# Slots of the key pages, and the places of the state decode, the head norms and the bias split, in a hybrid decoder layer

## The diff under test

The key and value pages ring through slots 6, 7, 10, 11, 0, 1 in place of 6, 7, 0, 1, 2, 3, and block 4 of w_in, the states, w_ple and the first expert's loads change slots to match. The decode of the states is woven with block 6, in halves, ahead of the softmax's place in the list; its decay moves to ScalarE (`states_f`), and one fused VectorE instruction per head replaces three wide ones per token. The recurrence's heads are squared with their sampled columns and normed one by one. GpSimd's bias split becomes casts on ScalarE and subtractions on VectorE among the value pages, and its loads are issued then; GpSimd takes the sampled columns of one multiplication (`silu_s`).

```diff
-    BLOCK_SLOT = [0, 2, 4, 8, 10, 4, 8]
+    BLOCK_SLOT = [0, 2, 4, 8, 2, 4, 8]
-    PAGE_SLOTS = (6, 7, 0, 1, 2, 3)
+    PAGE_SLOTS = (6, 7, 10, 11, 0, 1)
-        states = ring[:, 10:12, :]...
+        states = ring[:, 2:4, :]...
...
-        for m in range(4):
-            work(QUARTER, "block", 6, m)
+        HALVES = [(QUARTER / 2, "block", 6, m, k) for m in range(4) for k in range(2)]
+        for p, b in zip("aabababb", (0, 2, 0, 4, 2, 6, 4, 6)):
+            if p == "a":
+                work(0.0, "states", b)
+                work(0.0, "states", b + 1)
+            work(2.0 if p == "a" else 2.6, f"hgd_{p}", b)
+            work(*HALVES.pop(0))
         work(0.0, "w_out", 0)
...
         for h in range(HH):
             for p, cost in zip("aebcd", (2.0, 4.0, 3.0, 5.0, 4.0)):
                 work(cost, f"hg_{p}", h)
+                if p == "e" and h == HH - 1:
+                    for c in range(HH - 2):
+                        work(0.5, "head_norm", c)
...
-        for p, b in zip("aabababb", (0, 2, 0, 4, 2, 6, 4, 6)):
-            work(2.0 if p == "a" else 3.0, f"hgd_{p}", b)
-            if (p, b) == ("a", 2):
-                work(0.0, "hg_sq", HH - 1)
+        work(0.5, "head_norm", HH - 2)
         for j in range(NCHUNK):
             PAGES.append((T_V + 2.6 * j, 1.2, "seq_v", j))
+            if j in (2, 4, 7):
+                PAGES.append((T_V + 2.6 * j + 1.0, 0.0, "bias", j // 3 if j != 4 else 1))
...
             load_w_in(2)
+            pages(cache_k, 0, 2, CPG * 2)
+            pages(cache_k, 0, 3, CPG * 3)
             load_w_in(3)
-            load_w_in(4)
-            for c in range(2, NS):
-                pages(cache_k, 0, c, CPG * c, (S("pt_mm"), 4 * (PAGE_SLOTS[c] // 2) + 4))
+            for c in range(4, NS):
+                pages(cache_k, 0, c, CPG * c, (S("pt_mm"), 4))
...
+            def states_f(b):            # ScalarE
+                if b == 0:
+                    act.wait_ge(S("st_in"), 16)
+                for h in range(HH):
+                    f = A(states[:, b, h, :], states[:, b, h, :], ACT.Copy, scale=proj[:, HF + h, T + b:T + b + 1])
+                f.then_inc(S("st_f"), 1)
...
             def hgd_a(b0):              # VectorE
                 for b in (b0, b0 + 1):
                     dve.wait_ge(S("vb_mm"), b + 1)
-                    TT(t, bank[6 + b % 2]..., kb, M).then_inc(S("vb_used"), 1)
-                    d(TT(states[:, b, :, :], states[:, b, :, :], fb, M))
-                    TT(states[:, b, :, :], states[:, b, :, :], t, SU).then_inc(S("st_new"), 1)
+                    dve.wait_ge(S("st_f"), b + 1)
+                    for h in range(HH):
+                        last = STT(states[:, b, h, :], bank[6 + b % 2][:, h * P:(h + 1) * P], k_new_T[:, h, b:b + 1],
+                                   states[:, b, h, :], M, AD)
+                    last.then_inc(S("st_new"), 1)
...
             def hg_b(h):                # TensorE
                 if h == 0:
+                    pe.wait_ge(S("st_new"), B)
...
+            def head_norm(h):           # TensorE
+                pe.wait_ge(S("hg_sq"), h + 1)
+                pe.wait_ge(S("hs_ev"), 4 + h)
+                mm(bank[3][:, 0:NT], ones[:, :], sq4[1][:, h, :], start=True, stop=True).then_inc(S("hs_mm"), 1)
...
-            norm_a(1)
+            head_norm(HH - 1)
...
-            split_bias(32, 32)          # GpSimd
-            split_bias(64, 64)
-            g(gp.tensor_tensor(b_up_rows[64:128, :], ..., ALU.subtract))
...
+            def bias(k):                # ScalarE
+                act.wait_ge(*((S("bup_in"), 48) if k == 0 else (S("dve_stage"), AT[f"bias_{k - 1}"])))
+                if k == 0:
+                    A(b_up_parts[32:64, :], b_up_rows[32:64, :], ACT.Copy)
+                r = slice(96 if k == 2 else 64, P)
+                A(b_up_parts[r, :], b_up_rows[r, :], ACT.Copy).then_inc(S("bias_cast"), 1)
```

More of the change, by code:

```diff
@@ L167, in hybrid_layer_kernel @@
         STAGES = {
-            "pool_stage": ["const_a", "const_b", "const_c", "const_d", "new_rows", "bup_ok", "codes_ok"],
+            "pool_stage": ["const_a", "const_b", "const_c", "const_d", "new_rows", "silu_s", "codes_ok"],
             "pe_stage": ["g_ready", "ff_mm", "qnat_mm", "lfn_mm", "snew_mm", "st_o", "lgT_mm", "lg_mm", "rk_mm", "tot_mm"],
             "act_stage": ["lb_exp", "ff_exp", "ff_ln", "c8_ok", "snew_ok", "hf_sig", "f_ok", "knew_ok", "st_o_ev", "lgT_ok", "gT_ok"],
-            "dve_stage": ["lb_in", "ff_na", "ff_w", "lf_one", "lfT_ok", "q_nat", "lf_nat",
+            "dve_stage": ["lb_in", "ff_na", "ff_w", "lf_one", "lfT_ok", "q_nat", "lf_nat", "bias_0", "bias_1",
                           "stz_zero", "tot_ok", "list_ok", "moe_done"],
@@ L209, in hybrid_layer_kernel @@
         rep_rows = rstd[:, 0:256]
-        states = ring[:, 10:12, :].rearrange("p a (b h v) -> p (a b) h v", h=HH, v=P)
+        states = ring[:, 2:4, :].rearrange("p a (b h v) -> p (a b) h v", h=HH, v=P)
         k_rows, v_rows = rows[:, :, 0:512], rows[:, :, 512:1024]
@@ L229, in hybrid_layer_kernel @@
         rs4 = (arena_at(3712 + 4 * NT, 4 * NT).rearrange("p (c t) -> p c t", c=4), proj[:, HQ:HQ + 4, :])
-        NORM_BANKS = ((3, 2, 4, 3), (0, 1, 5, 6))
+        NORM_BANKS = ((3, 2, 4, 3), (3, 3, 3, 3))
         OUT_BANKS = ((2, 4), (0, 1))
@@ L273, in hybrid_layer_kernel @@
         order_no = small[:, 112:113]
+        minus_one = small[:, 113:114]
         rest = tuple(arena_at(512 * i, 512) for i in range(5))
@@ L282, in hybrid_layer_kernel @@
         b_down_sb = arena_at(6016, D)[0:E, :]
-        w_ple_sb = ring[:, 3, :].rearrange("p (c n) -> p c n", n=D)
-        p_rows = ring[:, 2, 0:3 * PLE].rearrange("p (i d) -> p i d", i=3)
+        w_ple_sb = ring[:, 11, :].rearrange("p (c n) -> p c n", n=D)
+        p_rows = ring[:, 10, 0:3 * PLE].rearrange("p (i d) -> p i d", i=3)
         p_T = hi_rows[:, :, :].rearrange("p a b -> p (a b)")[:, 0:2 * NT].rearrange("p (c t) -> p c t", c=2)
@@ L504, in _ @@
                 pages(cache_v, 32, (NCHUNK + j) % NS, CPG * j, (S("k_used"), NCHUNK - NS + j + 1))
+            sp.wait_ge(S("z_ok"), 1)
+            for j in range(3):
+                load(b_up_rows[E * (j + 1):E * (j + 2), :], b_up[0], "bup_in")
             with sp.Fori(1, NCHUNK // NS) as t:
@@ L531, in _ @@
                 expert(0, 0, True, s)
-            v_free(2)
-            v_free(3)
+            v_free(10)
+            v_free(11)
             load(p_rows[:, 0:2, :], p_prompt[0, 0].rearrange("(i p) d -> p i d", p=P), "wple_in")
@@ L536, in _ @@
             load(w_ple_sb, w_ple[0].rearrange("(c p) n -> p c n", p=P), "wple_in")
+            sp.wait_ge(S("st_out"), 16)
+            for s in (2, 3):
+                expert(0, 0, True, s)
             sp.wait_ge(S("fo_ev"), 1)
@@ L540, in _ @@
             load(b_down_sb, b_down[0], "wr_in")
-            sp.wait_ge(S("mix_ok"), 4)
-            for j in range(3):
-                load(b_up_rows[E * (j + 1):E * (j + 2), :], b_up[0], "bup_in")
             sp.wait_ge(S("h_mm"), KC)
@@ L547, in _ @@
                 expert(0, 0, True, s)
-            sp.wait_ge(S("st_out"), 16)
+            sp.wait_ge(S("pw_mm"), KC)
             for s in (10, 11):
-                expert(0, 0, True, s)
-            sp.wait_ge(S("pw_mm"), KC)
-            for s in (2, 3):
                 expert(0, 0, True, s)
@@ L593, in _ @@
             fill(eps, EPS)
+            fill(minus_one, -1.0)
             fill(ident[:, :], 0.0)
@@ L665, in _ @@
                 last.then_inc(S("k_mul"), 1)
[L667 to L672, removed]
-            split_bias(32, 32)
-            split_bias(64, 64)
[L675 to L679, removed]
+            gp.wait_ge(S("silu_sig"), 1)
+            gp.tensor_tensor(proj[:, HQ:HQ + 4, T:NT], proj[:, HQ:HQ + 4, T:NT], tmp4[:, :, T:NT], ALU.mult)\
+              .then_inc(S("pool_stage"), once("pool_stage", "silu_s"))
             gp.wait_ge(S("u_ready"), 2 * KC)
@@ L912, in hgd_a @@
                 if b0 == 0:
-                    pe.wait_ge(S("hg_ats"), HH)
-                    pe.wait_ge(S("hg_o_ev"), HH)
+                    pe.wait_ge(S("nat_ev"), 9)
+                    pe.wait_ge(S("fx_z"), FH)
+                    pe.wait_ge(S("fx_pt"), FH)
                 for b in (b0, b0 + 1):
                     if b >= 2:
-                        pe.wait_ge(S("vb_used"), b - 1)
+                        pe.wait_ge(S("st_new"), b - 1)
                     mm(bank[6 + b % 2][:, :], negsel[:, b, :], hi_rows[0:B, 2, :], start=True, stop=True)\
@@ L922, in hgd_b @@
                 if b0 == 0:
-                    pe.wait_ge(S("hg_S"), HH)
+                    pe.wait_ge(S("fx_o_ev"), FC)
+                    pe.wait_ge(S("pool_stage"), AT["silu_s"])
                 for b in (b0, b0 + 1):
@@ L936, in hg_b @@
                 if h == 0:
-                    pe.wait_ge(S("nat_ev"), 9)
-                    pe.wait_ge(S("fx_z"), FH)
-                    pe.wait_ge(S("fx_pt"), FH)
```

(83 more changed lines are left out.)

## The computation

```python
proj = rmsnorm(h) @ w_in            # HGRN2 q | f | i | gate, FoX q | k | v | forget
f_h = lb + (1 - lb) * sigmoid(hf);  k_h = 1 - f_h
# HGRN2, 4 heads, state 128x128 per head (and per sampled token):
#   S_t = diag(f_t) S_{t-1} + k_t v_t^T,  o_t = S_t^T q_t
o_h = head_rmsnorm(o_h, g_hg_out) * silu(hg)
# FoX, 8 heads of 64: softmax(q k / 8 + sums of log f) v
#   sampled tokens: over 16 cached pages of 128 rows each, and themselves
o_f = head_rmsnorm(o_f, g_fox_out)
h = h + concat(o_h, o_f) @ w_out
h = h + moe(rmsnorm(h))             # router, top 4 of 32 experts, clamped SwiGLU, b_up and b_down
h = h + sigmoid(h @ w_ple_gate) * (p @ w_ple)
y = rmsnorm(h)
```

## Baseline

| | |
|---|---|
| median of 3 runs | 1517.61 us (1514.83 to 1521.1) |
| the profiled execution | 1518.69 us, span 1516.9 us |
| TensorE matmul / weight load busy | 1293.9 us (85%) / 611.6 us (40%) |
| VectorE / ScalarE / GpSimd busy | 416.0 us / 227.6 us / 178.7 us |
| moved | 516.62 MB, mean 341 GB/s |
| first expert matmul on the chain of waits | 469.80 us |

### Profiler output for the unedited kernel

The page is one execution under the profiler, slowest core; times in us unless marked ns, Lnnn a source line. Parts: engine busy times, 40 slices in busy tenths (PEclk is TensorE's granted clock), DMA queues, the critical chain, the costliest instruction groups (busy, mean ns, idle before and its releaser), DMA issues.

```text
span 1516.9 us, 17993 instructions
## 1 busy us (share of the span) xinstructions
PE 1293.9 (85%) x6461; PEld 611.6 (40%) x6461; DVE 416.0 (27%) x786; ACT 227.6 (15%) x448; POOL 178.7 (12%) x172
## 2 busy tenths in 40 slices
PE   6996877767987999988988888889889888898787
PEld 3674554125663334333333333233333333333346
DVE  3365546226644112011110210121102101201223
ACT  2221423111121101101101101011011010110111
POOL 4389960004000000000000000000000000000000
PEclk9997887767697999999999999999999999999898
DMA  9397667992435899999999999999999999999940
GB/s 322 110 355 269 218 212 270 372 396 57 148 130 206 347 416 418 418 418 416 419 418 418 416 419 419 416 417 419 419 416 417 419 419 416 418 418 418 415 161 29
DMA packets 130777, 516.62 MB, mean 341 GB/s; under 512 B 13666, under 2 KB 18579, under 8 KB 96851
## 3 DMA queue, kind: packets, MB, share of 16 engines
q1 hardware_dynamic: 120914, 501.65, 83.2%
q10 hardware_dynamic: 9680, 13.94, 2.7%
q0 software_dynamic: 144, 0.52, 0.1%
HBM read 511.54 MB, written 4.53 MB: 340 GB/s over the span
## 4 chain that ended last, share of the span: by engine, by line
PE 34%; DMA 25%; SPq 23%; DVE 7%; issue 4%; ACT 3%; POOL 3%; ACTq 0%; DVEq 0%; POOLq 0%
DMA ring<-in_w_up_dram 23%; SPq L516 11%; SPq L520 9%; PE bank L1125 6%; PE bank L1156 6%; PE bank L731 4%; PE bank L1100 3%; POOL ring L664 3%; SPq L484 2%; PE bank L1228 2%; PE bank L999 2%; DVE arena L1636 1%; PE bank L927 1%; DMA ring<-in_cache_v_dram 1%; PE bank L698 1%
## 5 line engine op out<-in xcount | busy, mean ns | idle before, releaser
L1125 PE MATMUL bank<-ring,proj 128*64 128x512 f32 x2112 | 491.7, 599 | 78.4 <-DMA ring<-in_w_up_dram 76.8
L1125 PEld LDWEIGHTS bank<-ring,proj 128*64 128x64 f32 x2112 | 138.1, 136 | 425.4 <-DMA ring<-in_w_up_dram 221.2
L1156 PE MATMUL bank<-ring,arena 128*64 128x512 f32 x1056 | 237.1, 602 | 6.7 <-ACT arena L1484 6.7
L1966 DVE TENSOR_SCALAR arena<-bank 128x512 f32<-128x512 f32 x33 | 22.8, 692 | 777.8 <-PE bank L1134 777.8
L1156 PEld LDWEIGHTS bank<-ring,arena 128*64 128x64 f32 x1056 | 73.7, 138 | 148.2 <-issue 139.6
L731 PE MATMUL bank<-uT,ring 128*128 128x264 f32 x448 | 119.0, 418 | 0.8 <-issue 0.8
L664 POOL TENSOR_TENSOR ring<-ring,rows 128x512 f32<-128x512 f32 x84 | 103.1, 1266 | 44.9 <-ACT rows L1316 27.1
L1480 ACT ACTIVATE arena<-arena 128x512 f32<-128x512 f32 x33 | 20.8, 630 | 563.2 <-DVE arena L1966 563.2
L731 PEld LDWEIGHTS bank<-uT,ring 128*128 128x128 f32 x448 | 88.0, 204 | 26.3 <-issue 9.5
L1636 DVE TENSOR_REDUCE arena<-ring 128x32 f32<-128x2048 f32 x32 | 72.6, 2280 | 23.1 <-POOL ring L664 23.1
L1100 PE MATMUL bank<-arena,proj 128*128 128x128 bf16 x816 | 60.5, 228 | 11.3 <-DVE arena L1945 11.3
(11 more groups left out here) (349 smaller groups left out, 977.6 us busy)
## 6 DMA issues: line engine op xcount, KB each, us to landing
ring<-in_w_up_dram SPq DMA_DIRECT2D x264, 1024.0 KB, 20.8
ring<-in_w_down_dram SPq DMA_DIRECT2D x132, 1024.0 KB, 23.7
ring<-in_cache_k_dram SPq DMA_DIRECT2D x128, 256.0 KB, 4.5
ring<-in_cache_v_dram SPq DMA_DIRECT2D x128, 256.0 KB, 4.6
ring<-in_w_in_dram SPq DMA_DIRECT2D x5, 2048.0 KB, 16.1
ring<-in_w_in_dram ACTq DMA_DIRECT2D x2, 2048.0 KB, 14.1
ring<-in_w_out_dram ACTq DMA_DIRECT2D x2, 2048.0 KB, 10.6
ring<-in_w_ple_gate_dram SPq DMA_DIRECT2D x2, 2048.0 KB, 10.4
```

The source lines that it names most:

```text
L1125: last = mm(bank[q][64 * hf:64 * hf + 64, :], x_slots[:, k, 64 * u:64 * u + 64], ring[:, k, q * 1024 + hf * 512:q * 1024 + hf * 512 + 512] ...
L1156: last = mm(bank[4][at:at + 64, :], hidden_T[:, (kk % 4) * P + (kk // 4) * 64:(kk % 4) * P + (kk // 4) * 64 + 64], ring[:, 8 + kk // 2, (k ...
```

## Timing with the edit

Slower: a run takes 0.86% more time than it did.

The changed kernel took 1531.41 us, the median of six runs (1527.37 to 1532.6), against 1516.84 us for the kernel before in six runs: a ratio of 1.0086, 95% interval 1.0067 to 1.0106. It is slower by 0.9%, 14.6 us between the medians. The profiled execution took 1531.42 us, its span is 1529.7 us.

What follows compares the result with a forecast made beforehand. Transfers were taken to bound the kernel from about 530 us, so the gain had to come ahead of the experts. The terms 24 + 17.6 - 14 gave 27.6 us, so about 1490 us, between 1470 and 1512.

Steps and rivals of the forecast that it cites:

- What bounds the end: From about 530 us transfers bound the kernel; earlier changes move the end as much as the first expert matmul.
- The key pages, 17.6 us: GpSimd's longest wait for key pages goes with pages in free slots, bringing the keys' end forward by up to 17.6 us.
- 24 us off the stretch behind the values: Decode and three heads' norms leave the chain from 378.23 to 407.82 us: 24 of its 29.6 us gone.
- The charge of 14 us for the new place: Decode work in the in-order TensorE, VectorE and ScalarE queues of key pages and softmax, recurrence behind it: 14 us lost.
- The way to the other side: Decode delays last keys and softmax 25 us, key gain becomes waits, last norm costs 8: 1527 us; slower given 0.10.

## Afterwards

### Why the prediction was wrong

The main cause of the slower kernel is the new place of the states' decode. With the slots and the bias split alone the kernel took 1497.08 us; with the decode and the head norms moved as well it took 1531.41, against 1516.84 before. The mark to watch is the values' sum, TensorE's step behind the last of the 32 chunks of value pages. Between these two kernels it comes 34.8 us later (355.46 against 320.65 us), and the stretch from there to the first expert matmul is only 1.7 us shorter (128.3 against 129.9). The head norms are not what delays it: in the changed kernel TensorE's first of them runs at 398.70 us, behind the sum.

**What bounds the end: right.** The prediction said that transfers bound the kernel from 530 us on, and that a change ahead of the experts moves the end by as much as it moves the first expert matmul. That matmul moved by 13.9 us, the span by 12.8, and the rate there by 2 GB/s.

**The key pages, 17.6 us: right.** GpSimd's longest wait for key pages, 17.6 us, was to go, and the keys' end to come forward by up to as much. With the slots alone the last key reduction ended 17.6 us earlier (217.12 against 234.73) and the kernel took 15.4 us less.

**24 us off the stretch behind the values: failed.** The prediction took the decode and three heads' norms off the chain in front of the second half of the projection, and counted the rest of that chain as unmoved. The decode is gone from it; but the list of steps is sorted by modelled times, and the decode's modelled time pushed the recurrence behind ten chunks of values in the list, its first matmul behind fifteen (three before). Its first head began at 305.63 us instead of 260.87, and two of the four heads began behind the values' sum instead of one. With the list's values moved back by 20 us, so that the recurrence stood ahead of them again, the stretch fell to 107.0 us, 22.9 less than with the slots and the bias split alone, and the kernel took 1517.41 us. So the saving was sized nearly right, and what failed is that the recurrence would keep its place: with this order the stretch gave 1.7 us of the 24.

**The charge of 14 us for the new place: failed.** It measured 34.8 us at the values' sum, in three parts.

The first is 9.0 us at the keys. VectorE takes its work in order, and in the changed kernel the last two key reductions (L1660) stand behind the decode's updates (L1760), which wait 4.34 us in their midst (the profile names nothing for that wait; the matmuls L919 whose banks they read run on TensorE from 218.44 us, behind a half of block 6). VectorE's instructions of the changed kernel:

```profile
211.91 2.29 DVE L1660 TENSOR_REDUCE arena<-ring 128x32 f32<-128x2048 f32 x1
214.12 2.15 DVE L1760 SCALAR_TENSOR_TENSOR ring<-bank,small,ring 128x128 f32<-128x128 f32 x8
220.60 1.13 DVE L1760 SCALAR_TENSOR_TENSOR ring<-bank,small,ring 128x128 f32<-128x128 f32 x4 [4.34 <-issue]
222.26 1.13 DVE L1760 SCALAR_TENSOR_TENSOR ring<-bank,small,ring 128x128 f32<-128x128 f32 x4 [0.52 <-PE bank L919]
223.42 4.48 DVE L1660 TENSOR_REDUCE arena<-ring 128x32 f32<-128x2048 f32 x2
```

They end at 227.90 us; with the slots and the bias split alone they ended at 218.94:

```profile
212.27 6.67 DVE L1633 TENSOR_REDUCE arena<-ring 128x32 f32<-128x2048 f32 x3
```

The second is 12.8 us in the softmax. From the last key reduction to the first value chunk it was 18.5 us with the slots and the bias split alone, and it is 31.3 us here. TensorE's instructions show what stands in between: with the decode in its old place, six of the eight halves of block 6 had run ahead of the softmax's first step on TensorE; now decode (L919, L929) and block 6 (L731) are handed out among the softmax's short steps:

```profile
232.30 0.69 PE L816 MATMUL bank<-ident,rstd 128*128 128x128 f32 x2 [4.23 <-DVEq L1676]
232.78 3.73 PE L731 MATMUL bank<-uT,ring 128*128 128x264 f32 x8
...
237.13 1.98 PE L919 MATMUL bank<-hi_rows,masks 8*128 8x512 f32 x4
239.04 2.05 PE L731 MATMUL bank<-uT,ring 128*128 128x264 f32 x8
...
246.29 3.55 PE L929 MATMUL bank<-proj,ring 128*128 128x1 f32 x16
...
253.47 3.89 PE L731 MATMUL bank<-uT,ring 128*128 128x264 f32 x8
257.29 2.00 PE L919 MATMUL bank<-hi_rows,masks 8*128 8x512 f32 x4
```

The third is 13.0 us in the values, from the first chunk to the sum: 96.2 us against 83.2. ScalarE issues w_out only when the decode and block 6 are behind it: at 276.48 us, 17 us behind the first chunk, where with the slots and the bias split alone it did so at 229.22, 8 us ahead of it. So its 4 MB fall into the stream of values, which runs at 385 and 392 GB/s in the two stretches from 266 to 342 us, while 240 to 265 us move only 65. With w_out issued behind the values the sum came 12.3 us earlier, 2.0 of it already at the first chunk, and the kernel took 1518.71 us. When SyncE issued it in their midst, ScalarE was free and the first head began 11.6 us sooner, but the kernel still took 1529.84 us: the bytes cost the time, not ScalarE's stall of 19.57 us at their issue. The Trainium skill, "DMA: Bandwidth & Descriptors", section "Issuing engines are not separate DMA queues", says that transfers started by different engines run on the same 16 DMA engines and interleave; by that the move to another queue should not take the bytes' cost off the values, and this trace agrees, with 354.86 us for the values' sum against 355.46.

**The sum.** Forecast were 17.6 for the keys, 24 for the tail and 14 charged, 27.6 us gained. At the first expert matmul the slots and the bias split gained 19.2 us (450.59 against 469.80), the tail 1.7, and the charge was 34.8: 13.9 us lost.

**The way to the other side** named the right thing, the values and the recurrence starting late, and its 1527 us came near the measured time, but by chance, as its terms were others: it held that the key pages' gain would turn into waits elsewhere and the keys be held up by the whole 25 us. The gain was there in full, and the keys were held up by 9.0 us.

Not settled: the decode and the head norms were not run apart, so what the norms brought behind the values is within the 107.0 us of the run with the recurrence ahead. The store of the decoded states, 2 MB, moved with the decode from 403.39 to 272.67 us and so into the stream of values; no run put it elsewhere, and its share of the 13.0 us is not shown. Moving w_out and the recurrence both back gave 1514.62 us, less than their two gains added. With the recurrence ahead, w_out's bytes cost the values' sum 10.0 us when issued in the midst of the values but only 3.4 us at their start, where TensorE still waits for the recurrence and the transfers have time to spare (253 GB/s in 265 to 290 us without w_out, 341 with it).

### What to carry to other kernels

Work taken off the end of a chain has to be paid where it is put: before the move, read which resource waits at the new place. Here TensorE's and VectorE's queues were what held back the value pages' transfers, and 25 us of decode put among the keys and the softmax, with w_out's loads pushed behind it, moved the values' end by 34.8 us. When an order is sorted from modelled times, a step that is added moves every later one: compare the order of the queues before and after, the DMA issues among them, since a load that falls from an idle stretch into a saturated one costs its bytes (here 10.0 and 11.7 us for the 4 MB of w_out in the midst of the values). And time the parts of a change alone: the slots and the bias split together were 1.35% faster, inside a change that was 0.9% slower.

### What the runs showed of the hardware

Two transfers of 2 MB each held ScalarE for 19.57 us at their issue while the values' stream ran (385 GB/s in 266 to 304 us), where the same two took 0.39 and 0.53 us in the kernel before, issued ahead of the first value chunk. Their landing took 30.0 us in the median instead of 10.6. A busy stream alone does not give the 19.57 us: with SyncE as their issuer, in the midst of the same stream, the two took 3.65 us, and with the recurrence moved ahead ScalarE issued them at the stream's start in 5.33. In both runs in which ScalarE stalled it had issued a store of 2 MB 1.9 to 3.8 us earlier; which of the two made the wait, the stream or that store, is not shown. An engine that computes should issue such loads before the stream, or leave them to one that does not compute, even if here the stall itself was hidden behind the values.
